# First weight panels taken by halves of columns and the first chunk by three tiles, in a hybrid attention and convolution layer

## What was changed

The first chunk needs three x tiles instead of four (X_SPAN entry 4), tile 3 is a chunk of its own (entry 6), and more of the following chunks have 128 columns. The first four panels are laid out by halves of output columns, so each half is loaded, cast and waited for by the chunks of its own columns; the first panel is loaded ahead of x tile 3, and both halves of panel 3 ahead of x tile 5. The places of transposes, statistics and casts follow. The selection chain of a unit is spread over five items also where the unit before does not select. obf has two buffers, with the identity and the positional terms in the second one, and one wait of PE moves to item 0. The order of the second eight x tiles changes.

```diff
@@ -48,10 +48,10 @@
 FILL_BANKS = (2, 7)
 CONV_EARLY = 2
 
-GATED = (4, 6)
-X_ORDER = tuple((pi, ci) for ci, pis in ((0, (0, 1, 2, 3)), (5, (0, 1)), (1, (2, 3)), (7, (0, 1)), (2, (0, 1, 2, 3)), (3, (0, 1, 2, 3)))
-                for pi in pis)
-X_SPAN = {0: (0, 512, 4), 1: (0, 512, 8), 2: (4, 512, 12), 3: (4, 512, 16), 5: (0, 256, 6), 7: (2, 256, 8)}
+GATED = (3, 4, 5)
+X_ORDER = ((0, 4), (1, 4), (0, 6), (1, 6), (2, 0), (3, 0)) + tuple((pi, ci) for ci in (5, 7, 9, 3, 2) for pi in range(4))
+X_SPAN = {0: (0, 512, 4), 2: (4, 512, 16), 3: (4, 512, 12), 4: (0, 384, 3), 5: (0, 128, 5), 6: (3, 128, 4), 7: (1, 128, 6),
+          9: (2, 256, 8)}
 FIRST_PANELS = 4
 Panel = namedtuple("Panel", "src slot after")
 Chunk = namedtuple("Chunk", "seg panel col bank tile ci t0 n eng")
@@ -211,9 +211,7 @@
         pan = [T("pan%d" % i, [128, 16, 256], BF16) for i in range(2)]
         cA = T("cA", [128, CA_N], F32)
         cB = T("cB", [128, 32], BF16)
-        ident = T("ident", [128, 128], BF16)
         cC = T("cC", [128, 512], BF16)
-        peT = T("peT", [128, 64], BF16)
         kcbT = T("kcbT", [128, 4, 127], BF16)
         vcb = T("vcb", [128, 4, 161], BF16)
         ex = T("ex", [128, 2, 512], BF16)
@@ -224,7 +222,8 @@
         stat = T("stat", [128, 64], F32)
         pT = [T("pT%d" % i, [128, 512], BF16) for i in range(3)]
         oc = T("oc", [128, 2, 4, 161], F32)
-        obf = T("obf", [128, 512], BF16)
+        obf = [T("obf%d" % i, [128, 512], BF16) for i in range(2)]
+        ident, peT = obf[1][:, 0:128], obf[1][:, 128:192]
         sm = T("sm", [128, 2, 3, 12], F32)
         imp = T("imp", [128, 4, 32], F32)
         top8 = T("top8", [128, 8], F32)
@@ -293,14 +292,15 @@
         s_gs = sem("s_gs")
         s_sc, s_sa, s_cut, s_pv, s_cch = (sem("s_" + n) for n in ("sc", "sa", "cut", "pv", "cch"))
         s_fs, s_fw = sem("s_fs"), sem("s_fw")
-        s_msk, d_sel, d_turn = sem("s_msk"), sem("d_sel"), sem("d_turn")
+        s_msk, d_sel = sem("s_msk"), sem("d_sel")
+        d_turn = [sem("d_turn%d" % i) for i in range(2)]
         d_keep = [sem("d_keep%d" % i) for i in range(2)]
         s_za, s_cv, s_my = sem("s_za"), sem("s_cv"), sem("s_my")
         s_fsq, s_frs, s_fsc = sem("s_fsq"), sem("s_frs"), sem("s_fsc")
         s_lg, s_ls = sem("s_lg"), sem("s_ls")
 
 
-        order = [8 * a + 2 * c + b for a in range(2) for b in range(2) for c in range(4)]
+        order = [8 * a + 2 * c + b for a in range(2) for b in ((0, 1), (1, 0))[a] for c in range(4)]
 
         def bias_col(seg, t):
             return cA[:, FMB[seg] + t:FMB[seg] + t + 1]
...
@@ -444,9 +444,9 @@
                 if lo == 0:
                     panel_ready(i)
                     bank_free(i)
+                    if c.panel < FIRST_PANELS and i - first[c.panel] < 2:
+                        pe.wait_ge(s_cast, 2 * c.panel + c.tile % 2 + 1)
                 for kc in range(lo, hi):
-                    if c.panel < FIRST_PANELS and first[c.panel] == i and kc % 8 == 0:
-                        pe.wait_ge(s_cast, 2 * c.panel + kc // 8 + 1)
                     rhs = cols(c, kc)
                     out = psb[c.bank][:, 0:c.n]
                     if c.seg not in ("pa", "pc"):
@@ -468,7 +468,7 @@
 
             def compress(seg, src, bank, pe_off):
                 lo = index[seg, 0, 0]
-                pe.wait_ge(s_ea, ea_at[index["kc" if seg == "w1k" else "vc", 3, 3]])
+                pe.wait_ge(s_ea, ea_at[index["kc" if seg == "w1k" else "vc", 3, 2]])
                 for half in range(2):
                     panel_ready(lo + half)
                     w = pan[panels[chunks[lo + half].panel].slot]
@@ -499,14 +499,15 @@
 
             def keep_busy(n):
                 for _ in range(n):
-                    mm(psb[0][:, 0:128], ident[:], ident[:], True, True)
+                    mm(psb[0][:, 0:128], ident, ident, True, True)
 
             pe.wait_ge(s_id, 2)
             keep_busy(80)
-            for tt in range(4):
+            for tt in range(3):
                 transposes(tt)
-                keep_busy(24)
-            later = {5: (4,), 6: (5,), 8: (6,), 10: (7,), 12: (8,), 13: (9,), 14: (10,), 15: (11,), 17: (12,), 19: (13,), 21: (14,), 23: (15,)}
+                keep_busy((24, 24, 40)[tt])
+            later = {1: (3,), 9: (4,), 13: (5,), 16: (6,), 19: (7,), 23: (8,), 26: (9,), 28: (10,), 30: (11,), 36: (12,), 37: (13,),
+                     38: (14,), 39: (15,)}
             for n, i in enumerate(of_seg("kc", "vc")):
                 pe.wait_ge(s_hn, 2 * X_SPAN[chunks[i].ci][2])
                 feature_chunk(i, all_cols)
@@ -573,6 +574,8 @@
                     pe.wait_ge(s_msk, msk_at[it])
                 else:
                     pe.wait_ge(s_sa, sa_at["item", it])
+                if it == 0:
+                    pe.wait_ge(s_ed, ed_at[index["vv", 15, 0]])
                 if j == 0 and u >= 8:
                     pe.wait_ge(s_ed, ed_at[index["vv", 2 * (u % 8) + 1, u // 8]])
                 a = j == 0 if br == 2 else it == win_end[u]
@@ -596,7 +599,6 @@
                     score(tt - 14)
                 token_chunk(index["vv", tt, 0], position)
             pe.wait_ge(s_halo, 2)
-            pe.wait_ge(s_ed, ed_at[index["vv", 15, 0]])
             for it, (u, j) in enumerate(items):
                 if it + 2 < len(items):
                     score(it + 2)
@@ -652,10 +654,11 @@
             act.activation(out=gtmp[:, 1:2], in_=gtmp[:, 0:1], func=AF.Square)
             def cast(k, half):
                 act.wait_ge(d_half[k] if half == 0 else d_rest[k], 16)
-                act.activation(out=pan[panels[k].slot][:, 8 * half:8 * half + 8, :], in_=stage[k][:, 8 * half:8 * half + 8, :],
+                to = pan[panels[k].slot][:, :, 128 * half:128 * half + 128].rearrange("p (k two) n -> p k two n", two=2)
+                act.activation(out=to, in_=stage[k][:, 8 * half:8 * half + 8, :].rearrange("p k (two n) -> p k two n", two=2),
                                func=AF.Identity).then_inc(s_cast, 1)
 
-            for tt in range(4):
+            for tt in range(3):
                 stat_ops(tt)
             cast(0, 0)
             cast(0, 1)
@@ -702,9 +705,9 @@
                                    func=AF.Silu, bias=hb[:, hc:hc + 1]).then_inc(s_hid, 1)
 
             act.wait_ge(d_cA, 16)
-            stat_before = {3: (4,), 5: (5,), 6: (6,), 7: (7,), 8: (8,), 9: (9,), 10: (10,), 11: (11,), 12: (12,), 13: (13,),
-                           14: (14,), 15: (15,)}
-            cast_before = {0: ((1, 0), (1, 1)), 1: ((2, 0),), 2: ((2, 1),), 4: ((3, 0),), 5: ((3, 1),)}
+            stat_before = {0: (3,), 8: (4,), 10: (5,), 11: (6,), 14: (7,), 17: (8,), 20: (9,), 23: (10,), 26: (11,), 29: (12,),
+                           31: (13,), 33: (14,), 35: (15,)}
+            cast_before = {1: ((1, 0),), 2: ((1, 1),), 3: ((2, 0),), 5: ((2, 1),), 9: ((3, 0),), 10: ((3, 1),)}
             for n, i in enumerate(of_seg("kc", "vc")):
                 for tt in stat_before.get(n, ()):
                     stat_ops(tt)
@@ -841,8 +844,8 @@
                     dve.wait_ge(s_tr, j + 1)
                     pos = order[tt]
                     to = hown[:, :, pos // 2, 2:130] if pos % 2 else hctx[:, pos // 8, :, pos // 2 % 4, :]
-                    if half == 0 and tt in (8, 12):
-                        dve.wait_ge(s_cast, 6 if tt == 8 else 8)
+                    if half == 0 and tt == 8:
+                        dve.wait_ge(s_cast, 8)
                     dve.tensor_tensor(
                         out=to[:, half * 8:half * 8 + 8, :],
                         in0=psb[4 + j % 4][:].bitcast(BF16).rearrange("p (k t) -> p k t", k=8),
@@ -978,12 +981,12 @@
                         dve.wait_ge(s_cch, chain0[u + 1])
                     else:
                         dve.wait_ge(s_fw, FN * (u + 1))
-                        if u:
-                            dve.wait_ge(d_turn, 16 * u)
+                        if u >= 2:
+                            dve.wait_ge(d_turn[par], 16 * (u // 2))
                 for h in (2 * k - 2, 2 * k - 1):
                     acc = oc[:, par, h, 0:128]
                     dve.scalar_tensor_tensor(
-                        out=acc if br == 2 else obf[:, h * 128:(h + 1) * 128],
+                        out=acc if br == 2 else obf[par][:, h * 128:(h + 1) * 128],
                         in0=psb[ob + h // 2][:, (h % 2) * 129:(h % 2) * 129 + 128], scalar=gr[:, h:h + 1], in1=acc,
                         op0=ALU.mult, op1=ALU.add).then_inc(f, 1)
 
@@ -1053,7 +1056,7 @@
                     if 1 <= it - conv_from[tile] <= 5:
                         conv_step(tile, it - conv_from[tile])
                 for k in range(5):
-                    if selects(u) and selects(u + 1) and cmp_values_at(u, j - 1 - k):
+                    if selects(u + 1) and cmp_values_at(u, j - 1 - k):
                         chain_step(u + 1, k)
                 for k in range(3):
                     if selects(u) and j == n_items[u] - 3 + k:
```

(26 more changed lines are left out.)

## What the kernel has to compute

```python
hn = rmsnorm(x, norm_g)
proj = hn @ w_in + b_in              # 2048 -> 19504
(q, kc, vc, ks, vs, kw, vw, g_nsa, z_attn, u, c_c, c_b, z_conv, g_merge) = split(proj)
kcb = compress_blocks(kc, pe_k, w1_k, w2_k)
vcb = compress_blocks(vc, pe_v, w1_v, w2_v)
o_cmp, p_cmp = compressed_attention(q, kcb, vcb)
idx = select_blocks(p_cmp, S)        # top 8 of 32 blocks of 64 tokens
o_sel = selected_attention(q, ks, vs, idx)
o_win = window_attention(q, kw, vw)  # 512 tokens
o_attn = gb[0] * o_cmp + gb[1] * o_sel + gb[2] * o_win
y_attn = (o_attn * silu(z_attn)) @ p_attn
y_conv = (short_conv(u, c_b, c_c, conv_w, conv_b) * silu(z_conv)) @ p_conv
y = gm[0] * y_attn + gm[1] * y_conv
out = rmsnorm(x + y @ w_o, final_g)
```

## Where the time went without the edit

| | before |
|---|---|
| all runs | 2041.87, 2135.76, 1864.79 us |
| profiled execution | 1863.55 us |
| its span, slowest core | 1862.0 us (cores 1857.2 to 1862.0) |
| mean granted PE clock | 0.996 to 0.998 |
| PE / DVE / ACT / POOL busy | 1834.0 / 622.9 / 562.7 / 190.9 us |
| share of PE in the chain that ended last | 95% |

### Profiler output for the unedited kernel

The page is one execution under the profiler, slowest core; times in us unless marked ns, Lnnn a source line. Parts: engine busy times, 40 slices in busy tenths (PEclk is TensorE's granted clock), DMA queues, the critical chain, the costliest instruction groups (busy, mean ns, idle before and its releaser), DMA issues.

```text
span 1862.0 us, 32634 instructions; the slowest of 8 cores (1857.2 to 1862.0 us)
## 1 busy us (share of the span) xinstructions
PE 1834.0 (98%) x11869; PEld 1056.5 (57%) x11914; DVE 622.9 (33%) x1625; ACT 562.7 (30%) x925; POOL 190.9 (10%) x332
## 2 busy tenths in 40 slices
PE   7999999999999999999999999999999999999998
PEld 5654475675675676654455555555444444444787
DVE  3720024564554556661113333133111111101235
ACT  5711226656656654642220011110111100011013
POOL 0001011111111111210001000000000000000100
PEclk9999999999999999999999999999999999999999
DMA  9807424214214223345434434434434434334944
GB/s 308 256 13 106 68 34 76 49 35 76 56 37 74 50 40 64 79 86 92 89 69 73 86 68 76 83 69 73 86 68 79 80 68 86 73 71 106 251 94 159
DMA packets 66890, 163.40 MB, mean 88 GB/s; under 512 B 29232, under 2 KB 32816, under 8 KB 62768
## 3 DMA queue, kind: packets, MB, share of 16 engines
q0 software_dynamic: 31456, 105.35, 32.5%
q1 hardware_dynamic: 35280, 55.97, 9.9%
HBM read 253.85 MB, written 8.59 MB: 141 GB/s over the span
## 4 chain that ended last, share of the span: by engine, by line
PE 95%; DVE 2%; DMA 1%; issue 1%; ACT 0%; DVEq 0%; SPq 0%; ACTq 0%
PE psum L400 95%; DMA sb_R<-sb_obf 1%; PE psum L411 1%; DMA sb_R<-xctx 1%; DVE sb_hT L846 1%; DVE sb_obf L985 0%; DVE sb_hT L1110 0%; ACT sb_R L645 0%; DVE sb_sm L972 0%; DVE sb_hT L1120 0%; ACT sb_KV L816 0%; DVE sb_oc L985 0%; ACT sb_oc L731 0%; DVE sb_KV L894 0%; DVE sb_KV L1047 0%
## 5 line engine op out<-in xcount | busy, mean ns | idle before, releaser
L400 PE MATMUL psum<-sb_hT,sb_pan 128*128 128x512 bf16 (+3 forms) x4126 | 874.4, 361 | 6.0 <-DVE sb_hT L846 2.5
L400 PEld LDWEIGHTS psum<-sb_hT,sb_pan 128*128 128x128 bf16 x4160 | 405.8, 98 | 386.2 <-issue 10.7
L400 PE MATMUL psum<-sb_hT,sb_KV 128*128 128x512 bf16 (+2 forms) x2045 | 408.1, 360 | 0.7 <-DVE sb_hT L846 0.5
L400 PE MATMUL psum<-sb_R,sb_KV 128*128 128x512 bf16 (+1 forms) x1320 | 318.7, 349 | 2.4 <-ACT sb_oc L731 1.2
L400 PEld LDWEIGHTS psum<-sb_hT,sb_KV 128*128 128x128 bf16 x2048 | 199.8, 98 | 201.9 <-issue 2.3
L666 ACT ACTIVATE sb_KV<-psum,sb_cA 128x512 f32<-128x512 f32 (+2 forms) x144 | 92.3, 641 | 689.1 <-PE psum L400 689.0
L752 ACT ACTIVATE sb_pT<-psum 128x512 bf16<-128x512 f32 x392 | 234.0, 597 | 202.0 <-PE psum L400 199.3
L400 PE MATMUL psum<-sb_KV,sb_pT 128*128 128x129 bf16 x1728 | 169.1, 221 | 0.4
L400 PEld LDWEIGHTS psum<-sb_R,sb_KV 128*128 128x128 bf16 x1328 | 130.1, 98 | 69.1 <-issue 3.3
L1098 DVE TENSOR_TENSOR sb_KV<-psum,sb_KV 128x512 f32<-128x512 f32 x64 | 44.3, 692 | 373.1 <-PE psum L400 373.1
L400 PEld LDWEIGHTS psum<-sb_KV,sb_pT 128*128 128x128 bf16 x1728 | 131.9, 98 | 64.4 <-issue 2.0
(11 more groups left out here) (108 smaller groups left out, 987.5 us busy)
## 6 DMA issues: line engine op xcount, KB each, us to landing
sb_pan<-wpan POOLq DMA_DIRECT2D x120, 512.0 KB, 8.2
sb_KV<-wpan POOLq DMA_DIRECT2D x74, 512.0 KB, 8.2
sb_R<-xctx SPq DMA_DIRECT2D x8, 1024.0 KB, 10.1
sb_KV<-xctx SPq DMA_DIRECT2D x8, 1024.0 KB, 11.1
sb_hT<-xctx SPq DMA_DIRECT2D x8, 1024.0 KB, 21.9
out<-sb_hT SPq DMA_DIRECT2D x14, 512.0 KB, 2.7
sb_hT<-wpan SPq DMA_DIRECT2D x6, 1024.0 KB, 15.5
sb_R<-wpan POOLq DMA_DIRECT2D x6, 512.0 KB, 31.0
```

What stands on the lines that cost most here:

```text
L400: return pe.matmul(out, lhsT=lhsT, rhs=rhs, start=start, stop=stop, skip_group_check=True)
```

## Expected

TensorE, busy 98% of the span, was taken to bound the kernel. The terms -3.8 -0.3 +1.2 +1.0 -0.5 = -2.4 us from 1863.55 gave 1861 us, range 1856 to 1867.

## Measured

Change in run time: +0.22%.

The changed kernel takes 1869.62 us against 1864.79 us (medians of 21 runs each). The ratio is 1.0022 with a 95% interval of 1.0015 to 1.003, so it is slower by about 4.1 us. The forecast was 2.4 us faster. In some executions of either kernel the cores of one die run at a lower clock and take longer: the medians hold these too, while the ratio, and the times of cores 0 to 3 further down, leave them out.

What follows compares the result with a forecast made beforehand.

Steps and rivals of the forecast that it cites:

- The start moves from 28.54 to 24.7 us, 3.8 us gained: First panel matmuls: without tile 3's two gain products and normalisation they start at about 24.7 us, 3.8 us gained.
- The longer dummy run saves 0.3 us of low clock: First 3 us of panel work, at clock 0.51: longer dummy run may save at most 1.5 us, counted 0.3.
- 320 matmuls of 128 columns cost 1.2 us more: First projections: 62 ns against 57 ns for half a 256-column matmul, 1.7 us at most over 320, counted 1.2.
- The cast behind tile 5's statistics costs 1 us, with the later x tiles: Last first panel's second cast, now behind tile 5's statistics: 1 us of new waiting, there and for later x tiles.
- The forecast's own case for the other side: Later data order starves TensorE, about 3 us for the late cast, 5 us for tiles 4 to 11: 1868 us.
- Spreading the chain and the second result buffer give 0.5 us at most: Later TensorE waits, only 2.0 us for L1011 and 1.2 us for L731: at most 0.5 us gained.

Runs made afterwards that it cites:

- the chain in pairs of steps: Changed kernel with the cast ahead of tile 5's statistics and the chain spread over three items instead of five: 1858.6 us on cores 0 to 3, ratio 0.9982.

## Review

### Why the prediction was wrong

**The main cause.** The change makes the start of the panel work earlier, as forecast, and spares the low clock there, and loses all that in two places that the forecast took as small or as a gain. ScalarE casts the last half of the fourth weight panel behind the statistics of x tile 5, which now arrives after that panel: TensorE waits 3.4 to 4.4 us on each core near 52 us and then runs 16 matmuls at a lowered clock (0.50 on the slowest core), 1.5 to 2.5 us longer. With the cast put ahead of the statistics, the kernel gained 4.8 us (with the chain already in one piece). And the selection chain, spread over five items where the unit before does not select, hands over its selection 2.7 us later, and the mask made from it arrives later still: the spread cost 4.0 us in the changed kernel with the cast first and 4.3 us in the kernel before (slowest of cores 0 to 3). With both undone the kernel was 5.3 us faster than before; 4.8 + 4.0 - 5.3 = +3.5 us, and the changed kernel beside it measured +3.4 us.

**Step by step.**

- *The start moves from 28.54 to 24.7 us, 3.8 us gained.* It moved to 25.50 us on the slowest core of the profile, 3.0 us, where the first x tile landed later (its statistics began at 8.41 us, at 7.14 us on the slowest core of the kernel before); over the eight cores it moved from 28.8 to 25.2 us on average, 3.6 us. The mechanism held: two gain products and a normalisation fell away, and on that core TensorE waited for the third tile's gain products and not for the second cast.
- *The longer dummy run saves 0.3 us of low clock.* It saved what was there: the clock was 1.00 from 28.5 to 31.5 us where it had been 0.51, about 1.5 us. The idle time ahead of the first panel matmul fell from 2.51 to 1.24 us at the same time; which of the two kept the clock up was not separated.
- *320 matmuls of 128 columns cost 1.2 us more.* Mis-sized but small: 32 of them take 1.79 us from start to start (62.26 to 64.05 us), 55.9 ns each, and 16 of 256 columns take 1.75 us (81.02 to 82.77 us), 54.7 ns per 128 columns. The difference times 320 is 0.4 us. The durations that the forecast used hold the overlap of neighbours; starts don't.
- *The cast behind tile 5's statistics costs 1 us, with the later x tiles.* This is the first step that failed. It cost 4.8 us in time on one chip and, in the profile of the changed kernel, a wait of 3.9 us and 2.5 us of low clock. The order of events is in the trace: tile 5 lands one more 1 MB transfer later, behind both halves of the fourth panel (52.02 us, when ScalarE had been waiting for 3.25 us), its statistics take 2.2 us and the cast 1.9 us, which is 56.1 us, and TensorE wanted the cast at 52.3 us. What was left out besides is that a wait of this length can bring the low clock after it. The forecast's own case for the other side named 3 us for this wait, and its total, 1868 us, lay outside the range that the forecast gave.
- *Spreading the chain and the second result buffer give 0.5 us at most.* The second step that failed, in sign: the spread cost 4.0 us. The forecast looked at the waits that the burst of VectorE work caused (2.0 and 1.2 us) and not at who waits for the chain's result. The kernel before had no wait of TensorE above 0.4 us there, but VectorE did wait for the mask's transfer (0.80 us at unit 2 on core 4, up to 2.99 us on other cores): that path had no slack to give. The rest of the step held in direction: with the chain put back in one piece the way through attention is 1.7 us shorter than in the kernel before (1.1 us with the cast first as well), and the waits for L894 (0.8 us) and L731 of the kernel before are gone. Whether the second buffer or the moved wait brings the rest was not tried.

**Why 2.7 us of delay cost 4 us.** At unit 2, the first that selects, the small store of the selection took 4.1 to 4.8 us from its issue to the mask's load in the kernel before, and takes 7.7 to 10.8 us where it meets the weight panel's load, which the change doesn't move against the matmuls. That the two meet is read from the issue times. With the weight load 3.4 us behind the store the distance was 3.7 to 4.8 us at this unit, in every kernel that had the chain in one piece; with it 1.5 us behind (the chain in pairs of steps) it was 7.8 to 10.6 us, and with it 1.2 us behind (five items) 7.6 to 11.1 us. At the other three units the chain in one piece had 3.6 to 6.9 us, with the weight load 2.1 to 3.7 us behind, and the five items 7.1 to 10.7 us, with it between 0.9 us ahead and 1.2 us behind. A run in which only the weight load moves was not made, so this cause is argued from the times and not shown by an edit. The Trainium skill, "DMA: Bandwidth & Descriptors" (Queues, rings and completion order), says that each DMA engine serves the queues with work in turn, packet by packet, from which it follows that a small transfer beside a large one is slowed and not stopped; the times agree, 7.6 to 11.1 us against 3.7 to 4.8 us. Late masks are waited for at units 2, 10 and 18 (1.52, 1.94 and 1.39 us on the slowest core). At unit 26, the fourth such unit, the loss shows elsewhere: TensorE's wait for VectorE's evacuation near 733 us was 1.5 to 2.8 us per core in the kernel before and up to 3.4 us after, and 1.5 us on cores 0 to 3 with the chain in one piece. On the five profiled cores, over all kernels, on which VectorE had waited 1.1 to 1.5 us for that unit's mask, it was 3.0 to 3.4 us; five others, one of them in the kernel before, had 2.8 to 3.4 us after a wait of VectorE of 0.9 to 2.6 us at the same place that the profile puts down to ScalarE. So the late mask is one cause of it; whether it is behind the rest stays open. With the chain in pairs of steps this wait averaged 2.2 us and the waits for masked weights 0.3 us, and the kernel was 3.0 us faster than the kernel before, not 5.3: a part of the price of a spread chain does not show as waits of TensorE for masked weights.

### What to carry to other kernels

When transfers are reordered, follow the engine that consumes them in its own program order: an operation that is ready but stands behind one whose data now lands later inherits that lateness. Before a burst of small operations is spread to smooth an engine, look at who waits for its last result, and at which large transfer its small store will meet. Count with a wait of TensorE of several us that the chunk after it may run at half clock, and take the cost of short matmuls from start to start, not from their durations.

### What the runs showed of the hardware

A gap does not always bring the low clock. After 3.9 us of idle time the clock was 0.50 for 3.8 us. In the changed kernel a gap of 2.21 us near 733 us was followed by a granted clock of 0.54 over the next 3.4 us. In the kernel before a gap of 2.81 us near 728 us on core 5 left it at 1.00, and so did one of 3.39 us near 732 us on core 7 of the changed kernel. In the changed kernel with the chain in one piece, cores 0 and 6 had the same gap of 2.64 us ahead of the same 16 matmuls near 54 us: on core 0 the clock stayed at 1.00 and they took 3.61 us, on core 6, whose mean clock over the run was 0.987, it was 0.58 over 3.8 us and they took 5.19 us. So a gap of 2.2 us cost about 1.6 us more (3.4 us times 1 - 0.54), and a longer one nothing; what decides it these runs don't show.

The second surprise is the small store. Its four transfers hold 2 KB each (32 x 32 values of bfloat16); the mask's load followed 4.05 us after the first of them on one core, and 10.53 us after it when two weight loads of 512 KB each were issued 1.2 us behind the first. Over the cores of all profiles, at that unit, the distance was 3.7 to 4.8 us with the weight loads 3.4 us behind and 7.6 to 11.1 us with them 1.2 to 1.5 us behind; nothing in between was seen there.
